# The chunk stage of a hybrid decoder trunk: cross products of the array issued beside diagonal ones

## The chip, the cores and the metric

The kernel runs on one core of a Trainium2 chip. The metric is device time in microseconds (us), lower is better. Each time is that of one whole execution, taken several times; the trace is of one further execution, recorded by the profiler.

## What is computed

Two layers over 528 tokens (16 meta tokens and 512 inputs) of width 1024, all in float32. Layer 0 mixes tokens by RWKV-7 (12 heads of 64) beside a diagonal state-space group, layer 1 by attention; each has a gated MLP. The change touches RWKV-7 alone, whose recurrence is:

```python
def rwkv7_step(state, inp):
    r_t, w_t, k_t, v_t, kk_t, ka_t = inp
    sa = jnp.einsum('bhvk,bhk->bhv', state, -kk_t)
    state = (state * w_t[:, :, None, :] + sa[..., None] * ka_t[:, :, None, :]
             + v_t[..., None] * k_t[:, :, None, :])
    return state, jnp.einsum('bhvk,bhk->bhv', state, r_t)
...
_, y = lax.scan(rwkv7_step, state0, xs)
```

## The kernel before, in words

**Tiling.** The 528 steps are cut into 9 chunks of 64 (`C`, `CHUNKS`), the last with 16 tokens. Inside a chunk the recurrence is written as products of 64x64 matrices, with one triangular inverse per head, built by doubling in 5 levels (`LEVELS`; 3 in the last chunk, `SHORT_LEVELS`). Twelve heads are six pairs `p`, two heads to a pair: one on partitions 0 to 63, one on 64 to 127. Three pairs make a group `g` (`G3`), so there are two groups; copies and masks handle a group at a time.

**Quarters of the array.** A 64x64 product uses a quarter of TensorE's 128x128 array. Input partitions choose the rows, output partitions the columns. With input and output on the same half the product is on a diagonal quarter (`for h in HEADS`), else on a cross quarter (`for h, o in CROSS`). The two products of a pair always take both diagonal or both cross quarters.

**The functions of a chunk on TensorE** (lines 864 to 980):
- `products` (864): key products of the next chunk, diagonal. For each pair two moving tiles of 128 columns and three of 64, into bank `p % 2`. Product `n` waits on `ph_out` until ScalarE has copied product `n - 2`, which had the same bank.
- `residue` (892): cross; waits on `x_up` for ScalarE's copy of XB, one per group and level.
- `corrected` (901): waits on `t_mask` for VectorE's mask; cross and diagonal products alternate (in the last level diagonal alone).
- `removed` (914) and `solved` (933): cross, once per chunk and group.
- `stepped` (944): the state step of the chunk before, five diagonal products per pair and head; waits on `rec_cp`.
- `transposed` (880): diagonal and cross alternating, sets up the inverse of the next chunk.

**The loop of one level.** Residues on TensorE, masks into TM on VectorE (`residue`, 2191), corrections on TensorE, copies into XB on ScalarE (`corrected`, 1534), and the next level's residues. Every engine runs its own queue in the order in which the code issues it, so what stands between two steps of the loop is executed between them.

**What is dealt out between.** Before, TensorE runs both residue groups, then one filler, then both corrections: the solve of the chunk before in level 0, its state step for group 0 and 1 in levels 1 and 2, key product 0 in level 2, 1 and 2 in level 3, 3 and 4 in level 4, and key product 5 after the levels. Each key product needs VectorE's masks into MQA (`products`, 2174) and ScalarE's copy into BKV (`taken`, 1517); after each third one VectorE makes AT and XB of the next chunk (`first`, 2182). A state step needs ScalarE's state copy, into the tensor ALL (`stepped`, 1555), then two VectorE operations on SS0 (`stepped`, 2197). ScalarE has each filler's copies ahead of the level's XB copies. In chunks 3 and 4 VectorE also runs eight `scans` (2205), whose results GpSimd then rotates.

Lines in the profile are those of helpers: L668 is every matrix product, L1255 every ScalarE copy, L1765 every VectorE operation on two tensors. Work is told apart by tile names. In these `SS` is SS0, `ALL` the tensor holding the keys and, on ScalarE, the target of the state copy.

Of the kernel before, what the change touches and what calls it, by code (L numbers as in the profile page):

```python
# [93 lines left out]
def decoder_trunk(nc, a, out, stages=("mix0", "ffn0", "fox", "ffn1")):  # L94
    at = plan(stages)
    ctx = ExitStack()
    with ctx:
# [568 lines left out]
        def _(pe):  # L666
# [111 lines left out]
            if "mix0" in stages:  # L778
# [85 lines left out]
                def products(c, p):  # L864

                    t = slice(C * c, C * c + C)
                    n = PAIRS * c + p
                    if n >= 2:
                        pe.wait_ge(S("ph_out"), n - 1)
                    b = p % 2  # L870
                    b_t, k_t, v_t = AA[:, p, t], RKV[:, PAIRS + p, t], RKV[:, 2 * PAIRS + p, t]
                    for i, l in enumerate((b_t, k_t)):
                        for h in HEADS:
                            mm(BK[h, b, 2 * C * i:2 * C * i + 2 * C], l[h], ALL[h, p:p + 21:20, t])
                    for i, l in enumerate((b_t, k_t, v_t)):
                        for h in HEADS:
                            x = mm(BK[h, b, 4 * C + C * i:4 * C + C * i + C], l[h], IDENT[h, h])
                    x.then_inc(S("ph"), 1)
# [13 lines left out]
                def residue(c, n, g):  # L892

                    pe.wait_ge(S(f"x_up{g}"), (LEVELS + 1) * c + n + 1)
                    for q in range(G3):
                        p = G3 * g + q
                        for h, o in CROSS:
                            x = mm(BK[o, 2 + 2 * g, C * q:C * q + C], AT[h, c % 2, p, :], XB[h, c % 2, g, 0, q, :])
                    x.then_inc(S(f"t_mm{g}"), 1)
# [14 lines left out]
                def removed(c):  # L914

                    t = slice(C * c, C * c + C)
                    for g in range(2):
# [6 lines left out]
                        for q in range(G3):  # L924
                            p = G3 * g + q
                            to = lambda o: BK[o, 6 + g, C * q:C * q + C]
                            for h, o in CROSS:
                                mm(to(o), KK[h, p, t], SS0[h, p, :], True, False)
                            for h, o in CROSS:
                                x = mm(to(o), MQA[h, c % 2, p, 1, 1, :], BKV[h, c % 2, p, 2, :], False, True)  # L930
                        x.then_inc(S(f"rec_mm{g}"), 1)

                def solved(c, levels):

                    for g in range(2):
                        pe.wait_ge(S(f"rec_cp{g}"), 3 * c + 1)
                        pe.wait_ge(S(f"x_up{g}"), (LEVELS + 1) * c + levels + 1)
                        for q in range(G3):
                            p = G3 * g + q
                            for h, o in CROSS:  # L940
                                x = mm(BK[h, 6 + g, C * (G3 + q):C * (G3 + q) + C], XB[o, c % 2, g, 1, q, :], NG[o, p, :])
                        x.then_inc(S(f"rec_mm{g}"), 1)

                def stepped(c, g, short):

                    t = slice(C * c, C * c + C)
                    pe.wait_ge(S(f"rec_cp{g}"), 3 * c + 2)
                    for q in range(G3):
                        p = G3 * g + q
                        y = lambda h: BK[h, 6 + g, C * (G3 + q):C * (G3 + q) + C]  # L950
                        o = lambda h: BK[h, 6 + g, C * q:C * q + C]
                        if not short:
                            for h in HEADS:
                                mm(o(h), BKV[h, c % 2, p, 0, :], SA[h, p, :], True, False)
                            for h in HEADS:
                                mm(o(h), BKV[h, c % 2, p, 1, :], BKV[h, c % 2, p, 2, :], False, True)
                        for h in HEADS:
                            mm(y(h), SS0[h, p, :], RKV[h, p, t], True, False)
                        for h in HEADS:
                            mm(y(h), SA[h, p, :], MQA[h, c % 2, p, 0, 0, :], False, False)  # L960
                        for h in HEADS:
                            x = mm(y(h), BKV[h, c % 2, p, 2, :], MQA[h, c % 2, p, 1, 0, :], False, True)
                    x.then_inc(S(f"rec_mm{g}"), 1)
# [20 lines left out]
                for g in range(2):  # L984
                    transposed(0, g)
                for c in range(CHUNKS):
                    short = c == CHUNKS - 1
                    levels = SHORT_LEVELS if short else LEVELS
                    ahead = {} if short else {2: (0,), 3: (1, 2), 4: (3, 4)}
                    for n in range(levels):  # L990
                        for g in range(2):
# [6 lines left out]
                        if short and n == 0:  # L998
                            kernel_taps()
# [1467 lines left out]
```

## Time and profile before

| | us |
|---|---|
| median of 3 runs | 1560.97 |
| lowest, highest | 1559.73, 1561.11 |
| span of the profiled execution | 1557.4 |
| TensorE busy in it | 1503.1 (97%) |
| VectorE busy | 871.6 (56%) |
| ScalarE busy | 696.4 (45%) |

The profiled execution itself is known by its span, first to last instruction; launch and end lie around it. Matrix products are pipelined and have modelled ends, so TensorE's busy share says where it was occupied at all, not how many of its quarters worked. The chunk stage lies between about 186 and 377 us. A 64x64 product in float32 leaves two weight loads (PEld) and two products (PE) in the trace, so a pair of heads leaves four of each.

### The profile page before, as it was taken

The numbers are of one execution on the slowest core, as the hardware profiler recorded it, in microseconds if no ns is written. First come the engines' busy times: TensorE is split into PE (matmuls) and PEld (weight loads), VectorE is DVE, ScalarE is ACT, GpSimd is POOL, SyncE is SP. The second block draws the span as 40 slices with busy tenths as digits, with TensorE's granted clock in tenths as the row PEclk, the third lists the DMA queues.
The fourth block names the chain that finished last, engine by engine and source line by source line (L and its number), as shares of the span: only waits on it lengthen the run. The fifth ranks groups of instructions, "written<-read, shape, count | busy, mean of one in ns | idle before, by whom it ended". The sixth has DMA issues, their size and how long they took to land.

```text
span 1557.4 us, 39380 instructions
## 1 busy us (share of the span) xinstructions
PE 1503.1 (97%) x16474; PEld 1414.1 (91%) x16474; DVE 871.6 (56%) x1487; ACT 696.4 (45%) x1120; POOL 118.8 (8%) x257
## 2 busy tenths in 40 slices
PE   8999998899999999999999999999899999999998
PEld 7899888888699999999999999955699999999886
DVE  5678745444656676676333444366556676666222
ACT  5556243344435444443222687376535444443111
POOL 1450294300000000000000000000000000000000
PEclk9999999999999999999999999999999999999999
DMA  5222000001033333333232233230023323333331
GB/s 157 69 65 85 22 5 4 4 5 33 21 89 94 94 88 87 94 88 109 79 93 79 72 87 85 84 112 1 9 87 95 94 85 90 94 94 106 93 93 72
DMA packets 210749, 113.67 MB, mean 73 GB/s; under 512 B 8032, under 2 KB 207410, under 8 KB 210642
## 3 DMA queue, kind: packets, MB, share of 16 engines
q1 hardware_dynamic: 210034, 109.93, 24.3%
q10 hardware_dynamic: 608, 2.16, 0.4%
q8 instruction: 85, 1.39, 0.4%
q14 instruction: 22, 0.18, 0.0%
HBM read 109.95 MB, written 2.13 MB: 72 GB/s over the span
## 4 chain that ended last, share of the span: by engine, by line
PE 90%; ACT 4%; DVE 3%; issue 2%; SPq 1%; DMA 0%; ACTq 0%; DVEq 0%
PE BK L668 87%; PE BK L1197 2%; ACT XB L1255 1%; ACT PTT L1255 1%; DVE MQA L1765 1%; SPq L398 0%; ACT BKV L1255 0%; ACT L1255 0%; DVE WLO L1765 0%; ACT ALL L1255 0%; ACT WHI L1255 0%; PE BK L1131 0%; ACT PR L1255 0%; DMA PRAW<-in_ffn_conv_b_dram 0%; DVE PB L1765 0%
## 5 line engine op out<-in xcount | busy, mean ns | idle before, releaser
L1765 DVE TENSOR_TENSOR WLO<-RAW,WHI 128x1024 fp32r<-128x1024 f32 (+1 forms) x182 | 236.2, 1298 | 135.6 <-ACT WHI L1255 134.5
L1255 ACT ACTIVATE WHI<-RAW 128x1024 fp32r<-128x1024 f32 (+1 forms) x182 | 202.7, 1113 | 222.8 <-PE BK L668 222.0
L668 PE MATMUL BK<-YNH,WLO 128*128 128x264 f32 (+1 forms) x1216 | 247.6, 285 | 0.0
L668 PE MATMUL BK<-YNH,WHI 128*128 128x264 f32 (+1 forms) x1216 | 247.0, 284 | 0.0
L668 PE MATMUL BK<-YNL,WHI 128*128 128x264 f32 (+1 forms) x1216 | 246.3, 284 | 0.0
L668 PE MATMUL BK<-XNH,WHI 128*128 128x258 f32 (+1 forms) x1056 | 216.2, 286 | 0.6 <-DVE XNL L1772 0.6
L668 PE MATMUL BK<-XNH,WLO 128*128 128x258 f32 (+1 forms) x1056 | 213.5, 284 | 0.0
L668 PE MATMUL BK<-XNL,WHI 128*128 128x258 f32 (+1 forms) x1056 | 212.9, 283 | 0.0
L668 PEld LDWEIGHTS BK<-YNH,WHI 128*128 128x128 f32 x1216 | 189.5, 189 | 0.3 <-issue 0.2
L668 PEld LDWEIGHTS BK<-YNH,WLO 128*128 128x128 f32 x1216 | 188.5, 189 | 0.0
L668 PEld LDWEIGHTS BK<-YNL,WHI 128*128 128x128 f32 x1216 | 188.0, 188 | 0.0
L668 PEld LDWEIGHTS BK<-XNH,WHI 128*128 128x128 f32 x1056 | 165.0, 189 | 1.7 <-DVE XNL L1772 0.8
L668 PEld LDWEIGHTS BK<-XNL,WHI 128*128 128x128 f32 x1056 | 163.6, 189 | 0.0
L668 PEld LDWEIGHTS BK<-XNH,WLO 128*128 128x128 f32 x1056 | 163.2, 189 | 0.0
L1772 DVE SCALAR_TENSOR_TENSOR CA<-CP,PRM,CA 128x528 f32<-128x528 f32 (+1 forms) x176 | 133.1, 757 | 13.8 <-ACT CA L1255 2.0
L668 PE MATMUL BK<-GH,WLO 128*128 128x264 f32 (+1 forms) x528 | 140.7, 320 | 0.0
L668 PE MATMUL BK<-GH,WHI 128*128 128x264 f32 (+1 forms) x528 | 140.5, 320 | 0.2 <-DVE WLO L1765 0.2
L668 PE MATMUL BK<-GL,WHI 128*128 128x264 f32 (+1 forms) x528 | 140.3, 320 | 0.0
L1765 DVE TENSOR_TENSOR CP<-BK,RST 128x528 f32<-128x528 f32 (+1 forms) x88 | 61.8, 702 | 108.6 <-PE BK L668 101.2
L668 PEld LDWEIGHTS BK<-GH,WHI 128*128 128x128 f32 x528 | 87.5, 188 | 8.1 <-issue 0.6
L668 PEld LDWEIGHTS BK<-GL,WHI 128*128 128x128 f32 x528 | 87.5, 188 | 7.7
L668 PEld LDWEIGHTS BK<-GH,WLO 128*128 128x128 f32 x528 | 87.3, 188 | 7.6
(299 smaller groups left out, 2223.2 us busy)
## 6 DMA issues: line engine op xcount, KB each, us to landing
RAW<-in_ffn_w_up_dram SPq DMA_DIRECT2D x88, 512.0 KB, 3.9
RAW<-in_ffn_w_down_dram SPq DMA_DIRECT2D x32, 704.0 KB, 4.8
RAW<-in_odd_w_in_dram SPq DMA_DIRECT2D x24, 512.0 KB, 3.8
RAW<-in_even_w_in_dram SPq DMA_DIRECT2D x22, 512.0 KB, 3.9
CB<-cum_dram SPq DMA_DIRECT2D x8, 528.0 KB, 8.3
RAW<-in_even_w_out_dram SPq DMA_DIRECT2D x8, 512.0 KB, 4.0
RAW<-in_odd_w_out_dram SPq DMA_DIRECT2D x8, 512.0 KB, 4.0
XIN<-in_x_dram ACTq DMA_DIRECT2D x4, 512.0 KB, 5.6
```

Of the source, the lines that this page charges most:

```text
L668: return pe.matmul(o, l, r, start=start, stop=stop, skip_group_check=check)
L1197: x = pe.transpose(o, PR[0:w, t % BUFS, e, k0:k1], IDENT[0:w, 0:w])
L1255: return nc.scalar.activation(o, i, f, **kw)
L1765: return nc.vector.tensor_tensor(o, x, y, op)
L1772: return nc.vector.scalar_tensor_tensor(out=o, in0=x, scalar=s, in1=y, op0=op0, op1=op1)
```

## The change

The functions on TensorE are cut into parts of one pair of heads (`product_part`, `stepped_part`) or one pair of cross products (`residue_pair`, `removed_pair`, `solved_pair`), and the main loop issues a cross pair and a diagonal part by turns. Key products are dealt to other levels: the first two parts of product 0 of a chunk are issued one chunk earlier, between the two transposes; the rest of product 0, and product 1, go with level 0, products 2 and 3 with level 3, 4 and 5 with level 4. Five parts of a state step now stand ahead of the residues of levels 1 and 2, six beside them, four behind. Group 0's removal goes into level 4. On ScalarE the state copies and most key copies stand behind the level's XB copies. On VectorE the key products move with TensorE's, and the scans to chunks 5 and 6.

The diff, cut:

```diff
...
-                def products(c, p):
+                def product_part(c, p, k):
...
-                    if n >= 2:
+                    if k == 0 and n >= 2:
                         pe.wait_ge(S("ph_out"), n - 1)
...
+                    for h in HEADS:
+                        if k < 2:
+                            x = mm(BK[h, b, 2 * C * k:2 * C * k + 2 * C], (b_t, k_t)[k][h], ALL[h, p:p + 21:20, t])
+                        else:
+                            x = mm(BK[h, b, C * (k + 2):C * (k + 3)], (b_t, k_t, v_t)[k - 2][h], IDENT[h, h])
+                    if k == 4:
+                        x.then_inc(S("ph"), 1)
+
+                def products(c, p, lo=0, hi=5):
+                    for k in range(lo, hi):
+                        product_part(c, p, k)
...
+                def residue_pair(c, n, g, q):
+
+                    if q == 0:
+                        pe.wait_ge(S(f"x_up{g}"), (LEVELS + 1) * c + n + 1)
+                    for h, o in CROSS:
+                        x = mm(BK[o, 2 + 2 * g, C * q:C * q + C], AT[h, c % 2, G3 * g + q, :], XB[h, c % 2, g, 0, q, :])
+                    if q == G3 - 1:
+                        x.then_inc(S(f"t_mm{g}"), 1)
...
-                    ahead = {} if short else {2: (0,), 3: (1, 2), 4: (3, 4)}
                     for n in range(levels):
-                        for g in range(2):
-                            residue(c, n, g)
-                        if c:
-                            if n == 0:
-                                solved(c - 1, LEVELS)
-                            elif n < 3:
-                                stepped(c - 1, n - 1, False)
...
-                        for p in ahead.get(n, ()):
-                            products(c + 1, p)
+                        if n == 0:
+                            for q in range(G3):
+                                residue_pair(c, n, 0, q)
+                                if not short:
+                                    product_part(c + 1, 0, 2 + q)
+                            for q in range(G3):
+                                residue_pair(c, n, 1, q)
+                                if not short:
+                                    product_part(c + 1, 1, q)
+                            for g, q in pairs:
+                                if c:
+                                    solved_pair(c - 1, LEVELS, g, q)
+                                if not short and g == 0 and q < 2:
+                                    product_part(c + 1, 1, 3 + q)
...
+                        elif n < 3:
+                            if c:
+                                for k in range(5):
+                                    stepped_part(c - 1, n - 1, k)
+                            for g, q in pairs:
+                                residue_pair(c, n, g, q)
+                                if c:
+                                    stepped_part(c - 1, n - 1, 5 + G3 * g + q)
+                            if c:
+                                for k in range(11, 15):
+                                    stepped_part(c - 1, n - 1, k)
+                        else:
+                            p = 2 * n - 4
+                            products(c + 1, p, 0, 2)
+                            for q in range(G3):
+                                residue_pair(c, n, 0, q)
+                                product_part(c + 1, p, 2 + q)
+                            for q in range(G3):
+                                residue_pair(c, n, 1, q)
+                                product_part(c + 1, p + 1, q)
+                            if n == 3:
+                                products(c + 1, p + 1, 3, 5)
+                            if n == 4:
+                                for q in range(G3):
+                                    removed_pair(c, 0, q)
+                                    if q < 2:
+                                        product_part(c + 1, p + 1, 3 + q)
                         for g in range(2):
                             corrected(c, n, g, n == levels - 1)
+                    for g in range(1 if not short else 0, 2):
+                        for q in range(G3):
+                            removed_pair(c, g, q)
                     if not short:
-                        products(c + 1, PAIRS - 1)
                         transposed(c + 1, 0)
-                    removed(c)
-                    if not short:
+                        if c + 2 < CHUNKS:
+                            products(c + 2, 0, 0, 2)
                         transposed(c + 1, 1)
...
```

ScalarE's loop, then VectorE's:

```diff
...
-                    ahead = {} if short else {2: (0,), 3: (1, 2), 4: (3, 4)}
+                    ahead = {} if short else {1: (0, 1), 3: (2, 3)}
...
+                        for g in range(2):
+                            corrected(c, n, g, n == levels - 1)
+                        if c and n in (1, 2):
+                            stepped(c - 1, n - 1)
                         for p in ahead.get(n, ()):
                             taken(c + 1, p)
...
-                    ahead = {} if short else {2: (0,), 3: (1, 2), 4: (3, 4)}
+                    ahead = {} if short else {1: (0, 1), 3: (2, 3), 4: (4, 5)}
                     for n in range(levels):
                         for g in range(2):
                             residue(c, n, g)
+                        for p in ahead.get(n, ()):
+                            products(c + 1, p)
+                            if p % G3 == G3 - 1:
+                                first(c + 1, p // G3)
                         if c and n in (1, 2):
                             stepped(c - 1, n - 1)
...
-                        if c in (3, 4) and n < 4:
-                            scans(4 * (c - 3) + n)
...
+                        if c in (5, 6) and n < 4:
+                            scans(4 * (c - 5) + n)
```

In the rows that follow, which show the order of issue, a product is written as output, then moving and stationary operand; xN counts equal rows, and brackets name the semaphores waited for. XB,AT is a residue; SA,BKV with BKV, ALL,SS, MQA,SA and MQA,BKV are the five products of a state step.

TensorE, level 1 of an inner chunk, from the middle of the residues, before:

```order
L668 MATMUL BK<-XB,AT 64x64 x5
L668 MATMUL BK<-XB,AT 64x64 [waits x_up1]
L668 MATMUL BK<-XB,AT 64x64 x5
L668 MATMUL BK<-SA,BKV 64x64 [waits rec_cp0]
L668 MATMUL BK<-SA,BKV 64x64
L668 MATMUL BK<-BKV 64x64 x2
L668 MATMUL BK<-ALL,SS_122 64x64 x2
```

The same place in the changed kernel:

```order
L668 MATMUL BK<-MQA,BKV 64x64 x2
L668 MATMUL BK<-XB,AT 64x64 [waits x_up0]
L668 MATMUL BK<-XB,AT 64x64
L668 MATMUL BK<-SA,BKV 64x64 x2
L668 MATMUL BK<-XB,AT 64x64 x2
L668 MATMUL BK<-BKV 64x64 x2
L668 MATMUL BK<-XB,AT 64x64 x2
L668 MATMUL BK<-ALL,SS_122 64x64 x2
L668 MATMUL BK<-XB,AT 64x64 [waits x_up1]
L668 MATMUL BK<-XB,AT 64x64
L668 MATMUL BK<-MQA,SA 64x64 x2
```

The residues stood alone ahead of the step; now the step's first five parts come first and two residue products alternate with two step products.

TensorE, the opening of level 4 before (ALL with 128 columns and IDENT,ALL are key products):

```order
L668 MATMUL BK<-XB,AT 64x64 [waits x_up0]
L668 MATMUL BK<-XB,AT 64x64 x5
L668 MATMUL BK<-XB,AT 64x64 [waits x_up1]
L668 MATMUL BK<-XB,AT 64x64 x5
L668 MATMUL BK<-ALL 64x128 [waits ph_out]
L668 MATMUL BK<-ALL 64x128 x3
L668 MATMUL BK<-IDENT,ALL 64x64 x6
```

And now:

```order
L668 MATMUL BK<-ALL 64x128 [waits ph_out]
L668 MATMUL BK<-ALL 64x128 x3
L668 MATMUL BK<-XB,AT 64x64 [waits x_up0]
L668 MATMUL BK<-XB,AT 64x64
L668 MATMUL BK<-IDENT,ALL 64x64 x2
L668 MATMUL BK<-XB,AT 64x64 x2
L668 MATMUL BK<-IDENT,ALL 64x64 x2
```

The wide key products, with their wait on `ph_out`, moved from behind the residues to ahead of them.

ScalarE, levels 1 to 3 of an inner chunk, before (ALL is the state copy, BKV a key copy):

```order
L1255 ACTIVATE ALL<-BK 128x3x64 [waits rec_mm0]
L1255 ACTIVATE XB<-BK 128x384 [waits x_mm0]
L1255 ACTIVATE XB<-BK 128x384 [waits x_mm1]
L1255 ACTIVATE ALL<-BK 128x3x64 [waits rec_mm1]
L1255 ACTIVATE BKV<-BK 128x192 [waits ph_dve,rec_mm0]
L1255 ACTIVATE XB<-BK 128x384 [waits x_mm0]
L1255 ACTIVATE XB<-BK 128x384 [waits x_mm1]
L1255 ACTIVATE BKV<-BK 128x192 [waits ph_dve,rec_mm0] x2
```

And now:

```order
L1304 ACTIVATE XB<-BK 128x384 [waits x_mm0]
L1304 ACTIVATE XB<-BK 128x384 [waits x_mm1]
L1304 ACTIVATE ALL<-BK 128x3x64 [waits rec_mm0]
L1304 ACTIVATE BKV<-BK 128x192 [waits ph_dve,rec_mm0] x2
L1304 ACTIVATE XB<-BK 128x384 [waits x_mm0]
L1304 ACTIVATE XB<-BK 128x384 [waits x_mm1]
L1304 ACTIVATE ALL<-BK 128x3x64 [waits rec_mm1]
L1304 ACTIVATE XB<-BK 128x384 [waits x_mm0]
L1304 ACTIVATE XB<-BK 128x384 [waits x_mm1]
L1304 ACTIVATE BKV<-BK 128x192 [waits ph_dve,rec_mm0]
L1304 ACTIVATE BKV<-BK 128x192 [waits ph_dve,rec_mm1]
```

The state copy of levels 1 and 2 and the key copies of level 3 moved from ahead of the two XB copies to behind them.

## Rows read from the trace of the kernel before

**Rows 1.** The page, the chain that ended last, share of the span by engine.

```profile
PE 90%; ACT 4%; DVE 3%; issue 2%; SPq 1%; DMA 0%; ACTq 0%; DVEq 0%
```

**Rows 2.** Busy time, chunks 3, 4: length, PE, PEld, DVE, ACT, POOL, PEclk, DMA, GB/s.

```profile
254.39:275.19 20.80, 18.54 (x705) 17.86 (x701) 11.34 (x32) 8.46 (x25) 0.00 (x0) 1.00 0.02 4
275.19:298.13 22.94, 19.25 (x705) 18.21 (x701) 13.38 (x32) 8.89 (x25) 6.62 (x6) 1.00 0.02 5
```

**Rows 3.** Waits of TensorE, 193 to 377 us: total us, times, longest.

```profile
PE BK L668 <- ACT XB L1255: 17.2, 38, 1.2
```

**Rows 4.** Timeline of VectorE, chunk 3: start, duration, operation, [idle before <-releaser].

```profile
255.01 0.36 DVE L1765 TENSOR_TENSOR TM<-BK,LVL 128x192 f32<-128x192 f32 x1 [1.24 <-PE BK L668]
...
258.06 0.74 DVE L1765 TENSOR_TENSOR TM<-BK,LVL 128x192 f32<-128x192 f32 x2 [1.22 <-PE BK L668]
260.38 0.35 DVE L1765 TENSOR_TENSOR SS<-SS,BK 128x192 f32<-128x192 f32 x1 [1.58 <-ACT ALL L1255]
...
261.05 0.75 DVE L2211 TENSOR_TENSOR_SCAN U<-MAG,U 128x132 f32<-128x132 f32 x2
261.71 0.59 DVE L1765 TENSOR_TENSOR TM<-BK,LVL 128x192 f32<-128x192 f32 x2
...
266.40 0.74 DVE L1765 TENSOR_TENSOR TM<-BK,LVL 128x192 f32<-128x192 f32 x2 [0.81 <-PE BK L668]
267.40 0.42 DVE L1765 TENSOR_TENSOR MQA<-BK,MQ 128x256 f32<-128x256 f32 x1 [0.26 <-PE BK L668]
268.19 0.42 DVE L1765 TENSOR_TENSOR MQA<-BK,MQ 128x256 f32<-128x256 f32 x1 [0.36 <-PE BK L668]
268.65 0.36 DVE L1765 TENSOR_TENSOR AT<-MQA,ID 128x192 f32<-128x192 f32 x1
...
270.08 0.74 DVE L1765 TENSOR_TENSOR TM<-BK,LVL 128x192 f32<-128x192 f32 x2
...
275.81 0.36 DVE L1765 TENSOR_TENSOR TM<-BK,LVL 128x192 f32<-128x192 f32 x1 [1.25 <-PE BK L668]
```

**Rows 5.** Timeline of all engines, one level of chunk 0.

```profile
197.94 0.43 PEld L668 LDWEIGHTS BK<-XB,AT 64*64 64x64 f32 x12 [0.15 <-ACT XB L1255]
...
198.55 0.36 DVE L1765 TENSOR_TENSOR TM<-BK,LVL 128x192 f32<-128x192 f32 x1 [1.48 <-PE BK L668]
...
198.97 0.14 PEld L668 LDWEIGHTS BK<-TM,XB 64*64 64x64 f32 x2
...
199.26 0.14 PEld L668 LDWEIGHTS BK<-XB,TM 64*64 64x64 f32 x2
...
199.61 1.09 ACT L1255 ACTIVATE XB<-BK 128x384 f32<-128x384 f32 x2 [1.12 <-PE BK L668]
...
200.15 0.25 PEld L668 LDWEIGHTS BK<-XB,AT 64*64 64x64 f32 x6
```

**Rows 6.** Timeline of TensorE in the state step of chunk 3's level 1.

```profile
258.29 0.28 PE L668 MATMUL BK<-ALL,SS 64*64 64x64 f32 x4
258.41 0.28 PE L668 MATMUL BK<-MQA,SA 64*64 64x64 f32 x4
```

**Rows 7.** Timeline of ScalarE, chunk 3.

```profile
256.91 0.87 ACT L1255 ACTIVATE XB<-BK 128x384 f32<-128x384 f32 x2
260.02 0.33 ACT L1255 ACTIVATE ALL<-BK 128x192 f32<-128x192 f32 x1 [2.24 <-PE BK L668]
```

**Rows 8.** Busy time by stretch at the start of chunk 0, columns as in rows 2.

```profile
193.00:195.00 2.00, 0.76 (x26) 0.76 (x28) 1.12 (x2) 0.71 (x2) 1.87 (x3) 0.81 0.00 0
195.00:197.00 2.00, 2.00 (x55) 1.85 (x48) 0.64 (x2) 0.49 (x1) 2.00 (x4) 0.50 0.00 0
```

**Rows 9.** Timeline of VectorE at the end of chunk 4.

```profile
295.03 1.41 DVE L1765 TENSOR_TENSOR AT<-MQA,ID 128x192 f32<-128x192 f32 x1
```

**Rows 10.** Timeline of TensorE in a correction of chunk 4.

```profile
281.09 0.22 PE L668 MATMUL BK<-XB,TM 64*64 64x64 f32 x2
281.48 0.21 PE L668 MATMUL BK<-TM,XB 64*64 64x64 f32 x1 [0.16 <-issue]
```

More of the change, by code:

```diff
@@ L923, in removed @@
                         pe.wait_ge(S("ph_dve"), PAIRS * c + G3 * (g + 1))
[L924 to L930, printed above, removed]
+                    p = G3 * g + q
@@ L931, in removed, with solved_pair @@
+                    to = lambda o: BK[o, 6 + g, C * q:C * q + C]
+                    for h, o in CROSS:
+                        mm(to(o), KK[h, p, t], SS0[h, p, :], True, False)
+                    for h, o in CROSS:
+                        x = mm(to(o), MQA[h, c % 2, p, 1, 1, :], BKV[h, c % 2, p, 2, :], False, True)
+                    if q == G3 - 1:
                         x.then_inc(S(f"rec_mm{g}"), 1)
-                def solved(c, levels):
-                    for g in range(2):
+                def solved_pair(c, levels, g, q):
+                    if q == 0:
@@ L936, in solved @@
                         pe.wait_ge(S(f"rec_cp{g}"), 3 * c + 1)
                         pe.wait_ge(S(f"x_up{g}"), (LEVELS + 1) * c + levels + 1)
[L938 to L941, printed above, removed]
+                    p = G3 * g + q
+                    for h, o in CROSS:
+                        x = mm(BK[h, 6 + g, C * (G3 + q):C * (G3 + q) + C], XB[o, c % 2, g, 1, q, :], NG[o, p, :])
@@ L957, in stepped @@
[L957 to L963, printed above, removed]
+                        for k in range(2, 5):
+                            stepped_part(c, g, 5 * q + k)
@@ L985, in _ @@
                     transposed(0, g)
+                products(1, 0, 0, 2)
+                pairs = [(g, q) for g in range(2) for q in range(G3)]
                 for c in range(CHUNKS):
@@ L1568, in _ @@
                     levels = SHORT_LEVELS if short else LEVELS
-                    ahead = {} if short else {2: (0,), 3: (1, 2), 4: (3, 4)}
+                    ahead = {} if short else {1: (0, 1), 3: (2, 3)}
                     for n in range(levels):
-                        if c:
-                            if n == 0:
-                                solved(c - 1)
-                            elif n < 3:
-                                stepped(c - 1, n - 1)
+                        if c and n == 0:
+                            solved(c - 1)
+                        if n == LEVELS - 1:
+                            removed(c, 0)
+                        for g in range(2):
+                            corrected(c, n, g, n == levels - 1)
+                        if c and n in (1, 2):
+                            stepped(c - 1, n - 1)
                         for p in ahead.get(n, ()):
                             taken(c + 1, p)
-                        for g in range(2):
-                            corrected(c, n, g, n == levels - 1)
+                    if short:
+                        removed(c, 0)
+                    else:
+                        taken(c + 1, 4)
+                    removed(c, 1)
                     if not short:
-                        taken(c + 1, PAIRS - 1)
                         first(c + 1, 0)
-                    removed(c)
-                    if not short:
+                        taken(c + 1, 5)
                         first(c + 1, 1)
```

72 lines of the change are left out of this document (32 added, 40 removed).

## The prediction

> **What bounds the kernel now.** I read the chain of waits first: 90% of the span is TensorE [rows 1]. The change touches only the chunk stage, some 190 us of the span, so I then read one inner chunk of it, from its first residue product to that of the next chunk: 20.80 us, TensorE busy 18.54, at full granted clock [rows 2]. In the stage TensorE waited 17.2 us for ScalarE's copies into XB [rows 3]. VectorE's masks mark the levels of that chunk: 255.01, 258.06, 261.71, 266.40, 270.08, then 275.81 in the next chunk, so five levels of 3.05, 3.65, 4.69, 3.68 and 5.73 us [rows 4]. The loop around one level is bare in chunk 0, where nothing else stands in it [rows 5]: residue starts at 197.94, mask at 198.55 (+0.61), correction at 198.97 (+0.42), ScalarE's copy at 199.61 (+0.64), next residue at 200.15 (+0.54). That is 2.21 us. Inner levels last longer because TensorE's queue puts 1.75 us of state step or 0.8 to 1.6 us of key products between residue and correction, while the residues run alone.
>
> **The unit prices.** A slot is two products of 64 columns, one per head. State-step slots follow each other every 0.117 us (258.29, 258.41) [rows 6]. A residue group is three cross slots: its 12 weight loads take 0.43 us. A correction group is three cross and three diagonal slots, alternating: its 24 loads (twelve rows of two, of which the first and the last are shown) begin at 198.97 and 199.26 and so end 0.43 us after the first began [rows 5]. So a cross slot beside a diagonal one costs nothing extra (0.12 for both). A key product takes 0.79 us (267.40 to 268.19 [rows 4]): three narrow slots and two with 128 columns, (0.79 − 0.35)/2 = 0.22 each. ScalarE's two copies per level start 0.38 apart (0.87 for both, 0.49 one); a narrow copy takes 0.33 [rows 7].
>
> **The change part by part, by a walk through one inner chunk.** Nothing is added or removed: the same products, masks and copies stand in another order. Zero is the first residue of level 1; five parts of the first group's step have already run.
> Level 1: residues at 0 and 0.38, each beside a step part, end 0.74; four parts more, to 1.21. The mask would let the correction start at 0.61 + 0.42 = 1.03, so TensorE sets 1.21; corrections end 1.91. Copies start at 1.86 and 2.24. TensorE fills the wait with five parts of the second group's step (0.59), to 2.50, past the copy's 1.86 + 0.54 = 2.40. Level 1 lasts 2.5 instead of 3.65.
> But ScalarE's state copy now stands behind both XB copies: 2.62 to 2.95. VectorE's two state operations wait for it, and the next level's mask is queued behind them: in the trace copy to first operation is 0.36 (260.02 to 260.38) and the next instruction starts 0.67 later (261.05) [rows 4, 7]. So the mask of level 2 starts at 2.62 + 0.36 + 0.67 = 3.65, not 3.11, and its correction at 4.07 where TensorE was ready at 3.71. Before, this stall lay under the step itself.
> Level 2, the same way: corrections end 4.79, copies 4.71 and 5.09, state copy 5.47, VectorE free at 6.50. TensorE's two wide key slots (0.44) fit before the copy's release: residue of level 3 at 5.25.
> Level 3: TensorE would be ready at 5.25 + 1.17 = 6.42; the mask starts at 6.50 and the correction at 6.92, ending 7.62; copies 7.56 and 7.94. Level 4 opens with the wide slots of key product 4, whose bank is free only when ScalarE has copied product 2, and that copy is queued behind both XB copies: 7.94 + 0.38 + 0.33 = 8.65. TensorE, in order, holds the residues behind it: 8.70 + 0.44 = 9.14, where the XB copy alone would have given 8.10. This new wait costs 1.04.
> Level 4: residues with key parts 0.36 + 0.56, first group's removal 0.70 (two key parts beside it), corrections 0.70 (last level: diagonal slots alone), second removal 0.70, then transposes 0.35, wide slots 0.44, transposes 0.35: 4.16. The next chunk's first copy is released by the first transposes: 3.02 + 0.64 + 0.54 = 4.20. So 4.2.
> Level 0: the second group's copy releases its residue 0.79 late (second transposes at 3.81, + 0.64 + 0.54 = 4.99); 0.79 + 0.56 + 0.70 (solve) + 0.70 (corrections) + 0.59 (five step parts) = 3.34.
> Sum: 2.50 + 2.75 + 3.89 + 4.20 + 3.34 = 16.68, against 20.80: 4.12 saved, over seven chunks (1 to 7) 28.8 us.
> Chunk 0 has no state steps and starts at half clock (0.50 [rows 8]), now with two wide key slots ahead of its residues: between 0 and 4, I take 1.0, near the low end. Chunk 8 has three levels, no key products, and ends on state copies that now come later: between 0 and 2.5, I take 0.8.
> The scans move from chunks 3 and 4, where a scan (0.66 until the next instruction, 261.05 to 261.71 [rows 4]) lay under TensorE's step, to chunks 5 and 6, behind the state operations that now hold the mask. Levels 1 and 2 of two chunks: 4 × 0.66 = 2.6 lost.
> GpSimd's rotation slows VectorE operations whose operands all lie in SBUF: in chunk 4, with GpSimd busy 6.62 us, AT took 1.41 instead of 0.36 [rows 4, 9], and the chunk 22.94 us [rows 2]. This remains, at chunk 6. New is that the second state operation (a product in SBUF) now holds the loop. Up to 1.05 each, about six of them under GpSimd's work in chunks 1 to 3 and 7: between 0 and 6.3, I take 2.5, under the middle, since not every operation is hit.
> Sum: 28.8 + 1.0 + 0.8 − 2.6 − 2.5 = 25.5. The profiled span is 1557.4, 3.6 under the median; I keep that: 1561.0 − 25.5 = **1535.5 us**.
>
> **A rule against it.** The correction's mixed loads follow each other as fast as the residue's alone [rows 5], although cross and diagonal products use the same rows of the array. The Trainium skill ("TensorE: Matmul & The Clock Gate", Part 3, The mechanism) says that weight loads overlap running products "only when row_grp differs"; a cross and a diagonal slot share row groups. By that rule a shared slot would cost two, as in the second rival. This case's trace disagrees: 24 loads in the same 0.43 us as 12.
>
> **The rivals.**
> First, fewer waits. If the state operations and the copy of key product 2 came early enough, the stalls of 0.36, 0.50 and 1.04 and the 0.43 of level 0 would go: 14.3 a chunk, 7 × 2.3 = 16 us more, and the scan and rotation costs with them: 1514. Queue order in ScalarE speaks against it; half of it gives 1525.
> Second, the slots don't overlap across instruction kinds. With 0.234 per pair the same walk gives levels of 3.2, 3.1, 4.1, 5.1 and 3.9, 19.3 a chunk: 7 × 1.5 = 10.5, less 2.5 for the rotation: 1553. The gain left is TensorE's filled waits. Against it: the alternating corrections. That the alternation isn't built is excluded by TensorE's order, shown with the change.
> Third, more stops. TensorE stood for some 0.4 us in mid-correction with no semaphore open (281.09 to 281.48, "issue" [rows 10]); the same instructions now come in four fifths of the time. Two such stops in each of seven chunks: 7 × 0.8 = 5.6, and a third wait like that of level 4 in each: another 7: up to 1548.
> Fourth, **slower**: the granted clock. It fell to 0.50 at the start of chunk 0, after TensorE had been idle for most of 193 to 195 (0.76 of 2.00 busy) [rows 8], and the walk gives TensorE about 2.4 us of waits per chunk, the longest 1.04. TensorE's work is 14.3 us a chunk; at 1.2 instead of 2.4 GHz each microsecond of it costs one more. The gain is gone when 25.5 us of work, 22% of eight chunks' 114, runs at 1.2; half of it gives 1535.5 + 57 = 1592. Against it: waits for XB of up to 1.2 us [rows 3] left the two inner chunks at 1.00 [rows 2].
>
> **How the numbers follow.** Forecast 1529 to 1542, 70%; fewer waits (1514 to 1529) 10%; more stops (1542 to 1548) 10%; no overlap (1549 to 1556) 6%; slower 4%. The range 1524 to 1548 leaves out the last two and the far half of the first rival. About 0.2%, 3 us, is what a measurement of this kernel tells from no change. Faster 0.94, same 0.02, slower 0.04.
>
> **What would show it.** In the changed profile: inner chunks of 16 to 17.5 us; levels 1 and 2 at 2.4 to 2.9; residue and step loads starting within 0.02 us of each other; before level 4 an idle TensorE of about 1 us ended by a BKV copy; VectorE's mask of levels 2 and 3 directly behind the second state operation. Wrong if inner chunks stay above 19, if residue loads beside others stretch to 0.7 us a group, or if the clock in the stage is under 0.95.

## The result, and the profile after

The changed kernel takes 1552.24 us (median of 4 runs, 1550.24 to 1552.73) where the kernel before takes 1561.04 in the same comparison: ratio 0.9939, 95% interval 0.9927 to 0.9952. That is faster by 8.8 us, not by 25.5, and outside the predicted range.

One inner chunk, from its first residue to the next chunk's, in the changed kernel; columns as in [rows 2]. The first line is chunk 3, the second chunk 4:

```profile
251.79:271.59 19.80, 14.83 (x707) 13.90 (x698) 8.50 (x24) 8.11 (x25) 0.00 (x0) 1.00 0.02 4
271.59:292.67 21.08, 15.30 (x707) 14.16 (x697) 8.14 (x24) 8.19 (x25) 0.00 (x0) 1.00 0.02 5
```

TensorE's busy time in chunk 3 fell from 18.54 to 14.83 us, 3.7 us, and the chunk became only 1.0 us shorter. The alternation did its work on the array; most of what it freed came back as idle time. What ended that idle time stands in the waits of TensorE over the chunks 1 to 7 (210.77 to 351.71 us): total us, times, longest.

```profile
PE BK L668 <- issue: 24.8, 30, 1.5
PE BK L668 <- ACT BKV L1304: 6.3, 8, 0.9
PE BK L668 <- DVE TM L1817: 2.7, 5, 0.9
PE BK L668 <- ACT XB L1304: 0.8, 4, 0.3
```

The same seven chunks before (212.49 to 361.44):

```profile
PE BK L668 <- ACT XB L1255: 15.4, 33, 1.2
...
PE BK L668 <- issue: 0.4, 2, 0.2
```

The wait for XB [rows 3] is all but gone, as meant: 0.8 us of 15.4 are left. In its place stands "issue", time in which the engine waited for nothing that the profile shows: 24.8 us, 3.5 us per chunk. (Counted on the weight loads instead of the products, the same 30 stops come to 28.6 us.) Its rows in the timeline of TensorE's weight loads, between 253.5 and 264 us, come every 3.5 to 3.7 us:

```profile
256.22 0.13 PEld L668 LDWEIGHTS BK<-ALL,SS 64*64 64x64 f32 x1 [1.26 <-issue]
259.68 0.13 PEld L668 LDWEIGHTS BK<-BKV 64*64 64x64 f32 x1 [1.05 <-issue]
263.40 0.13 PEld L668 LDWEIGHTS BK<-ALL 64*64 64x64 f32 x2 [1.32 <-issue]
```

They stop in the middle of a state step or of a key product, on no fixed instruction and with no semaphore open. That is what a queue looks like that has run empty. The DMA view of chunk 3 has the other half of it: what was moved in 40 slices of 0.5 us each, then queue, kind: packets, MB, share.

```profile
GB/s 0 0 0 0 33 0 0 0 0 0 0 33 0 0 0 0 0 0 33 0 0 0 0 0 0 33 0 0 0 0 0 0 0 33 0 0 0 0 0 0
...
q8 instruction: 5, 0.08, 1.8%
```

Five packets of 16 KB in 19.80 us, all of them instructions. The trace holds each packet's start: 254.03, 257.32, 260.84, 264.54 and 268.17 us. The three stops above end 2.2 to 2.6 us after the first three of these, and the next packet starts 1.1 to 1.2 us after each of them.

A 64x64 float32 product is four instructions in this program (two loads, two products), an inner chunk some 1400 (the view above has 707 and 698 rows of it; the expectations below count 1416 with the semaphore waits). The scratch products below show that a packet holds 256 instructions, so a chunk is 5.5 such blocks. Over the seven chunks both kernels fetch 38 blocks. Three explanations were put on record before the experiments. **Theory D** (delivery): a block comes no faster than every 3.5 us, 14 ns an instruction, and overlapped slots use one up in about half of that. **Theory W**: the slots overlap as the walk has it, and the missing gain lies in waits between engines. **Theory O**: slots of different kinds don't overlap (the prediction's second rival, whose 1553 us is nearly the time measured).

### The profile page after: what moved, and what is told of

It is laid out like the page before. It is cut to its first block, busy times and chain, and to the rows that moved or that the text cites. A ratio compares the mean times of both kernels' runs of the same rounds, so it can differ in the third digit from the quotient of the medians.

```text
span 1550.2 us, 39380 instructions
## 1 busy us (share of the span) xinstructions
PE 1475.7 (95%) x16474; PEld 1385.0 (89%) x16474; DVE 867.2 (56%) x1487; ACT 693.6 (45%) x1120; POOL 118.6 (8%) x257
## 4 chain that ended last, share of the span: by engine, by line
PE 89%; ACT 4%; issue 3%; DVE 3%; SPq 1%; DMA 0%; DVEq 0%; ACTq 0%
PE BK L668 86%; PE BK L1246 2%; ACT XB L1304 1%; ACT PTT L1304 1%; SPq L398 0%; ACT L1304 0%; DVE WLO L1817 0%; DVE SS L1817 0%; ACT ALL L1304 0%; ACT WHI L1304 0%; PE BK L1180 0%; ACT PR L1304 0%; DMA PRAW<-in_ffn_conv_b_dram 0%; DVE MQA L1817 0%; DVE TM L1817 0%
```

## Experiments

Times are given as a difference from the kernel before, worked out as 1561 us times (ratio − 1), with the ratio's interval in brackets. The changed kernel is at −9.5 [−11.4, −7.5] on this scale. Each run was compared with runs of the kernel before taken beside it, so two variants are compared by way of the kernel before.

**probe.** Behind the chunk stage of the kernel before, four blocks of scratch products, in short:

```
+ for _ in range(128): quad_64()        # 2 diagonal + 2 cross, 64 columns
+ for _ in range(128): quad_128()       # the same, 128 columns
+ with pe.Fori(0, 16): 8 x quad_64()
+ with pe.Fori(0, 4): 64 x quad_64()
```

> The kernel before, with four blocks of scratch products of IDENT added on TensorE behind the chunk stage, where nothing else runs: (1) 128 groups of four 64x64 products written out one behind the other, two on the diagonal quarters and two on the cross quarters, 64 columns each, 2048 instructions; (2) the same with 128 columns, 2048 instructions; (3) the groups of (1) as 16 turns of a loop over 8 groups; (4) as 4 turns of a loop over 64 groups (1024 instructions a turn). A slot of two 64-column products takes 0.117 us. Theory D (delivery: TensorE gets its instructions in blocks of 256, one block per 3.3 to 4.0 us, 14 ns an instruction, and stands when they are used up): (1) 27 to 31 us with a stop at every block, (2) about the same 27 to 31 us although it has twice the columns, (3) 15 us, since the 128 instructions of its body are there already; (4) the same 15 us if the body stays, 27 to 31 us if it is fetched anew each turn. Theory O (products on cross quarters don't run beside products on diagonal quarters when one is of another kind, the second rival of the prediction): (1) and (3) 30 us, (2) 55 us. If the walk of the prediction were right and nothing limited delivery: (1) 15, (2) 27 to 28, (3) and (4) 15 us.

Busy time by stretch: the blocks (1), (2), (3), then the four turns of (4). Columns as above.

```profile
381.31:407.41 26.10, 15.10 (x924) 14.11 (x927) 0.00 (x0) 0.00 (x0) 0.00 (x0) 1.00 0.09 26
407.41:436.21 28.80, 28.47 (x1035) 27.91 (x1028) 0.00 (x0) 0.00 (x0) 0.00 (x0) 1.00 0.02 5
436.21:453.93 17.72, 17.72 (x1035) 16.42 (x1025) 0.00 (x0) 0.00 (x0) 0.00 (x0) 1.00 0.00 1
453.93:466.10 12.17, 8.34 (x520) 7.86 (x512) 0.00 (x0) 0.00 (x0) 0.00 (x0) 1.00 0.02 5
466.10:473.75 7.65, 7.65 (x518) 7.56 (x513) 0.00 (x0) 0.00 (x0) 0.00 (x0) 1.00 0.00 0
473.75:481.40 7.65, 7.65 (x518) 7.57 (x515) 0.00 (x0) 0.00 (x0) 0.00 (x0) 1.00 0.00 0
481.40:488.90 7.50, 7.50 (x516) 7.50 (x512) 0.00 (x0) 0.00 (x0) 0.00 (x0) 1.00 0.00 0
```

Weight loads in block (1), and from the second turn of (4) on:

```profile
389.60 1.95 PEld L668 LDWEIGHTS BK<-IDENT 64*64 64x64 f32 x128 [1.50 <-issue]
393.06 1.95 PEld L668 LDWEIGHTS BK<-IDENT 64*64 64x64 f32 x128 [1.50 <-issue]
396.55 1.95 PEld L668 LDWEIGHTS BK<-IDENT 64*64 64x64 f32 x128 [1.53 <-issue]
400.03 1.95 PEld L668 LDWEIGHTS BK<-IDENT 64*64 64x64 f32 x128 [1.53 <-issue]
...
464.63 24.31 PEld L668 LDWEIGHTS BK<-IDENT 64*64 64x64 f32 x1625 [1.52 <-issue]
```

Written out, exactly 128 loads (256 instructions with their products) run in 1.95 us, then TensorE stands for 1.5; a period of 3.48 us (393.06, 396.55, 400.03), 13.6 ns per instruction. With twice the columns and the same instructions the block takes 28.80 instead of 26.10: the stops are almost filled. In a loop the same products take 17.72, and from the second turn of the long loop on, with 1024 instructions in its body, 7.65 per turn, 0.119 per group of four products, without a stop: those turns move nothing on the instruction queue.

The pattern is D's in all four blocks, the times are not: (1) came out just under its 27 to 31 us, (3) at 17.72 instead of 15, and for (4) the expectation was miscounted, since four turns of 64 groups are twice the products of (1), some 30 us without a stop; they took 34.97 with the first turn's fetching. Theory O, which asked 30 us for (1) and (3) and 55 for (2), falls for these products, which are all of one kind. For different kinds the changed kernel itself speaks: in level 1 of chunk 3 the 24 residue loads, each pair beside a pair of step loads, start within 0.64 us (256.34 to 256.98), where they took 0.67 alone in the kernel before (257.45 to 258.12).

The rule on row groups that the prediction quoted from the Trainium skill ("TensorE: Matmul & The Clock Gate", Part 3, The mechanism) falls too, as the prediction reads it: four products on both kinds of quarters take 0.119 us, two take 0.117. The Trainium skill ("Runtime: NRT & Kernel Launch", Instruction fetch mechanics) states the 16 KiB blocks of 256 instructions, and the trace agrees; that crossing a boundary is "mostly hidden" the trace doesn't bear out, with 1.5 us idle at each in block (1).

**split** and **split_before.** The same columns with 96 more instructions per chunk, in the changed kernel and in the one before:

```
- x = mm(BK[h, b, 2 * C * k:2 * C * k + 2 * C], (b_t, k_t)[k][h], ALL[h, p:p + 21:20, t])
+ for j in range(2):
+     x = mm(BK[h, b, C * (2 * k + j):C * (2 * k + j + 1)], (b_t, k_t)[k][h], ALL[h, p + 20 * j, t])
```

> The changed kernel with each 128-column key product issued as two of 64 columns: 24 products and so 96 more instructions per chunk, the same columns through the array (two of 64 take 0.117 us where one of 128 takes 0.107). Theory D: 96 x 14 ns = 1.35 us per chunk more, 8 to 11 us in all, and more stops of TensorE marked issue. Theories W and O: the array's time alone, 0.1 us per chunk, 0 to 1.5 us in all.

> The kernel before with each 128-column key product issued as two of 64 columns, 96 instructions more per chunk, as in the run split. Theory D: the kernel before stood just above the delivery's 1416 x 13.6 ns = 19.3 us per chunk, with 20.8; 1512 instructions need 20.6 us, so it loses less than the changed kernel did (11.4 us), 2 to 8 us, and its trace shows more stops marked issue than the 0.4 us of before. Theory W: 0.1 us of the array's time per chunk, 1 us.

Measured: split +1.9 [−0.2, +3.9], so 11.4 us behind the changed kernel, where D said 8 to 11 and W at most 1.5. All of the change's gain is undone by instructions that move no column more. Their price on TensorE was set too low, though: its busy time over the seven chunks rose by 5.4 us (table below), not by 0.1 a chunk. With that in its sum W would ask for about half of what was lost, and the three blocks more, at 3.48 us each, ask for 10.4. split_before +5.3 [+3.6, +7.0], within D's 2 to 8; but its busy time rose by 4.4, which alone would be most of the loss, so this run doesn't tell D from W. Its "issue" over the seven chunks rose from 0.4 to

```profile
PE BK L668 <- issue: 3.7, 10, 0.6
```

**fewer.** The reverse, 144 instructions fewer per chunk: three of the five parts of each key product are left out from the third chunk on, and what stands in the banks is copied instead:

```
+ if c >= 2 and k in (1, 3, 4):
+     return
```

> The changed kernel, leaving out three of the five parts of the key products from the third chunk on (the products of k with r and kk, and the turns of k and v; what was in the banks is copied instead): 36 products, 144 of 1416 instructions fewer in each of the chunks 1 to 7, most of them in slots that the alternation has made free on the array. Theory D (one block of 256 instructions in 3.48 us, 13.6 ns an instruction, as the scratch products showed): 144 x 13.6 ns = 2.0 us per chunk, 12 to 15 us less than the changed kernel. Theory W (the missing gain is lost in waits between the engines): the parts that stand alone, 0 to 0.4 us per chunk, at most 3 us.

Measured −19.4 [−21.9, −16.9], 9.8 us better than the changed kernel. D asked for 12 to 15, W for at most 3. The direction and most of the size are D's, but the run by itself doesn't decide, since the parts left out also took 6.5 us off TensorE's busy time: "issue" over the seven chunks fell from 24.8 to 16.9, and the waits on the other engines rose (BKV from 6.3, TM from 2.7, VectorE's XB from 0.7):

```profile
PE BK L668 <- issue: 16.9, 18, 1.6
PE BK L668 <- ACT BKV L1306: 7.7, 8, 1.7
PE BK L668 <- DVE TM L1819: 6.2, 7, 1.4
PE BK L668 <- DVE XB L1819: 3.2, 3, 1.5
```

With less to fetch, part of the room goes to the next waits in line, those that the walk had.

**whole** and **alt_only.** The two halves of the change, each without the other. whole keeps the new dealing and writes each group in one piece:

```
- for q in range(G3):
-     residue_pair(c, n, 0, q)
-     product_part(c + 1, p, 2 + q)
...
+ for g, q in pairs:
+     residue_pair(c, n, g, q)
+ products(c + 1, p, 2, 5)
+ products(c + 1, p + 1, 0, 5)
```

> The changed kernel with the alternation alone undone: each group of residues, key products and state products is written out whole, in the level where the change has put it; ScalarE's and VectorE's orders and the number of instructions are as in the changed kernel. Undone, 30 cross slots of residues and some of the state step lose their neighbour on the diagonal: about 33 slots of 0.117 us, 3.9 us of the array's time per inner chunk. Theory D (a chunk can't be shorter than its 1416 instructions at 14 ns, 20 us): the array's need goes from 16.7 to 20.5 us and is then as large as the delivery, so a chunk becomes 0.3 to 1.0 us longer, 2 to 7 us in all. Theory W (the slots overlap as the walk has it, and the missing gain is lost in waits between the engines): 3.9 us a chunk, 20 to 27 us longer. Theory O (no overlap between kinds): within 2 us of the changed kernel.

alt_only takes the kernel before and issues its residues beside what already stood behind them:

```
+ for i in range(6):
+     residue_pair(c, n, i // G3, i % G3)
+     for f, x in beside[i:i + 1]:
+         f(*x)
```

> The kernel before with the alternation alone: its residues are issued pair by pair beside the state or key products that already stood in the same level; ScalarE's and VectorE's orders, the levels of the key products and state steps and the number of instructions are those of before. About six slots of 0.117 us are freed in each of levels 1 to 4, 2.8 us of the array's time per inner chunk. Theory D (delivery, 1416 instructions at 13.6 ns, 19.3 us a chunk, plus the waits that it can't use): the 20.8 us can fall by 0 to 0.8 us, 0 to 6 us in all, and stops marked issue appear. Theory W (the slots overlap and nothing limits delivery): 2 to 2.8 us per chunk, 14 to 20 us.

Measured: whole −12.2 [−14.8, −9.7], alt_only −8.7 [−11.1, −6.4]. Each half alone brings what both bring together. whole was a miss for D, which had it 2 to 7 us behind the changed kernel, and far from W's 20 to 27; O's "within 2 us" fits its time, but not the trace, where TensorE's busy time differs by 15.6 us between the two. The seven chunks of every kernel but tr_after side by side (length and TensorE's busy time from the busy-time view, waits from the waits, blocks from the instruction queue). Each line is one execution; scans56_before, which takes the same time as the kernel before, is 3 us longer here, so a difference of that size says little.

| kernel | length us | TensorE busy | wait: issue | wait: ACT XB | wait: ACT BKV | blocks | us per block |
|---|---|---|---|---|---|---|---|
| before | 148.95 | 131.53 | 0.4 | 15.4 | – | 38 | 3.92 |
| alt_only | 139.49 | 119.07 | 2.6 | 15.4 | – | 38 | 3.67 |
| whole | 141.39 | 121.17 | 11.2 | 1.3 | 6.0 | 38 | 3.72 |
| changed | 140.94 | 105.53 | 24.8 | 0.8 | 6.3 | 38 | 3.71 |
| key2 | 144.18 | 107.13 | 28.7 | 0.8 | 3.8 | 38 | 3.79 |
| split | 149.58 | 110.92 | 27.4 | 1.5 | 6.1 | 41 | 3.65 |
| split_before | 155.68 | 135.94 | 3.7 | 14.3 | – | 41 | 3.80 |
| fewer | 134.83 | 99.01 | 16.9 | 1.0 | 7.7 | 34 | 3.97 |
| merged | 142.14 | 109.63 | 19.1 | 1.7 | 6.1 | 37 | 3.84 |
| combined | 137.94 | 121.84 | 7.8 | 1.7 | 3.8 | 37 | 3.73 |
| scans34 | 138.92 | 105.83 | 21.4 | 1.3 | 6.3 | 38 | 3.66 |
| scans56_before | 151.91 | 131.40 | 2.3 | 16.7 | – | 38 | 4.00 |

From whole to changed the alternation takes 15.6 us off TensorE's busy time and 13.6 come back as "issue"; the length stays. The dealing takes 14 us of XB waits away and adds 11 of "issue" and 6 of BKV. No kernel gets under 3.65 us per block. But the expectations of D were not all met: alt_only gained more than 0 to 6, with few stops.

The packets of the instruction queue, read one by one from the traces of these twelve kernels, tie the stops to the delivery. Each of the 251 stops marked "issue" on the weight loads of the seven chunks ends 1.19 to 1.60 us after a packet has landed, and the next packet starts 1.03 to 1.75 us after TensorE has gone on. No packet starts less than 3.23 us after the one before it. So behind a stop a new block isn't asked for until TensorE has gone on into the one that came, and time lost to another wait was made up by a quarter of a microsecond at most (3.23 against the probe's 3.48). That fits fewer, whose packets lie up to 5.15 us apart and which still has 16.9 us of stops, and alt_only, where 20 of 37 distances are under 3.6 us with hardly a stop: more than half of its blocks already come at the pace of the probe.

**key2.** ScalarE's copy of key pair 2 goes between the XB copies of level 3:

```
  corrected(c, n, g, n == levels - 1)
+ if g == 0 and n == 3 and not short:
+     taken(c + 1, 2)
```

> The changed kernel with one ScalarE copy moved: the copy of key pair 2 (on which TensorE waits ahead of level 4, 0.9 us in most chunks) goes between the two XB copies of level 3 instead of behind them. Theory D: the wait shrinks and the next block of instructions is waited for in its place, 0 to 2 us in all. Theory W: 0.5 to 0.9 us per chunk, 4 to 7 us faster than the changed kernel.

Measured −9.4 [−11.7, −7.0], no gain. The wait for BKV fell from 6.3 to 3.8 us and "issue" rose from 24.8 to 28.7 (table): a wait taken away is handed to the next one in line. That is D, and it disposes of the BKV wait as the cause: W asked for 4 to 7 us.

**scans34** and **scans56_before.** VectorE's eight scans put back to chunks 3 and 4, and moved alone in the kernel before:

```
- if c in (5, 6) and n < 4:
-     scans(4 * (c - 5) + n)
+ if c in (3, 4) and n < 4:
+     scans(4 * (c - 3) + n)
```

> The changed kernel with VectorE's eight scans of S5 back in chunks 3 and 4. The prediction's term for them was 2.6 us: expected by it, 2.6 us slower. Theory D: while TensorE waits for instructions a late VectorE costs less, 0 to 2 us.

> The kernel before with the eight scans moved to chunks 5 and 6, and nothing else. By the prediction's term 2.6 us faster than before; theory D sets no limit here (before stands 1.5 us a chunk over the delivery), so the same 1 to 3 us.

Measured: −12.0 [−14.4, −9.5] and +0.2 [−1.2, +1.6]. Both expectations had the prediction's term the wrong way round: it charged 2.6 us for the scans in chunks 5 and 6 of the changed kernel, so putting them back could only gain, and in the kernel before it named no gain for moving them. The second run shows that in the kernel before the place costs nothing, and that the 1 to 3 us of the expectation were wrong. The first is 2.5 us better than the changed kernel, with overlapping intervals: neither a cost of nothing nor one of 2.6 is excluded.

**tr_after** and **merged.** Two tries to need fewer instructions for the same result. merged issues three 64-column cross copies as one of 192 columns (the first half of the diff); tr_after does that too, and issues the 24 turns onto partitions 0 to 63 as transposes (the second half):

```
-     for h, o in CROSS:
-         x = mm(BK[o, 3 + 2 * g, C * (G3 + q):C * (G3 + q) + C], IDENT[h, h], XB[h, c % 2, g, 1, q, :])
+ for h, o in CROSS:
+     x = mm(BK[o, 3 + 2 * g, C * G3:2 * C * G3], IDENT[h, h],
+            XB[h, c % 2, g, 1, :, :].rearrange("p q t -> p (q t)"))
...
+ if h.start == 0:
+     return pe.transpose(o, x, IDENT[h, h])
+ return mm(o, x, IDENT[h, h])
```

> The changed kernel with fewer instructions for the same result: the 24 turns per chunk whose output lies on partitions 0 to 63 are issued as transposes (one load and one product, as the 16 transposes at line 821 show, instead of two and two), and the three cross copies of a group in the first inverse step as one product of 192 columns. 48 + 32 = 80 instructions fewer per inner chunk of 1416. Theory D: 80 x 14 ns = 1.1 us per chunk, 7 to 10 us faster than the changed kernel. Theory W: most of these lie in slots that the array gives free, 0 to 0.3 us per chunk, at most 2 us. Theory O: half of the array's time of 24 products, 0.6 us per chunk, 4 us.

> The changed kernel with the three 64-column cross copies of a group in the first inverse step issued as one of 192 columns: the same columns and the same output, 32 instructions fewer per inner chunk of 1416. Theory D: 32 x 13.6 ns = 0.44 us per chunk, 2.5 to 4 us faster than the changed kernel. Theory W: 0 to 0.5 us.

Measured: tr_after +41.7 [+39.2, +44.0], 51 us behind the changed kernel, against every theory. Its weight loads in the first inverse step of a group (line 867 is the transpose):

```profile
271.99 0.10 PEld L867 LDWEIGHTS BK<-IDENT,XB 64*64 64x64 f32 x1
272.16 0.19 PEld L668 LDWEIGHTS BK<-IDENT,XB 64*64 64x64 f32 x2
272.42 0.10 PEld L867 LDWEIGHTS BK<-IDENT,XB 64*64 64x64 f32 x1
272.59 0.19 PEld L668 LDWEIGHTS BK<-IDENT,XB 64*64 64x64 f32 x2
272.85 0.10 PEld L867 LDWEIGHTS BK<-IDENT,XB 64*64 64x64 f32 x1
```

An ordinary load starts 0.17 us behind a transpose and the next transpose 0.26 behind that: 0.43 for a pair that takes 0.117 as two products. So the run says nothing on delivery. merged is at −10.8 [−13.0, −8.7], 1.3 us better than the changed kernel, less than D's 2.5 to 4 and with overlapping intervals: inconclusive.

**combined.** whole, merged and key2 in one.

> The changed kernel without its alternation, with the merged cross copies and with the earlier copy of key pair 2: the three edits of whole, merged and key2 in one. Theory D: the 32 instructions fewer are what counts, 1 to 4 us faster than the changed kernel; theory W: the sum of a loss of 20 us and gains of 4 to 7 us, 13 us slower or more.

Measured −12.2 [−14.4, −10.1]. It is certainly faster than the kernel before; its interval overlaps the changed kernel's, so that it is better than that isn't shown. W's 13 us slower is excluded.

## Why the prediction was wrong

**What held.** The prices and the walk. Taking the stops marked "issue" on the weight loads out of each level of the changed kernel's chunks 1 to 7 leaves 2.51 to 2.61 us for level 1 (walk 2.50), 2.19 to 2.57 for level 2 in six chunks of seven (2.75), 3.07 to 4.13 for level 3 (3.89), 3.83 to 4.88 for level 4 (4.20) and 2.81 to 3.24 for level 0 (3.34). All 28.6 us of stops off the 140.94 leave 16.05 us per chunk; the walk had 16.68. The wait for a BKV copy ahead of level 4 came as described (up to 0.9, priced 1.04), residue and step loads start within 0.02 us of each other, and the clock stayed at 1.00 in all seven chunks, so that the fourth rival had no part. The prediction's own sign of being wrong came too: six of the seven chunks took more than 19 us (19.44 to 21.08).

**What failed: the stops, at nothing in the sum and at 0.8 us a chunk in the third rival.** The prediction saw the stop in mid-correction [rows 10], saw that "the same instructions now come in four fifths of the time", and then left stops out of its sum and charged two of 0.4 us per chunk in the rival alone, because that is how long the one stop shown had lasted. The stops measured 28.6 us in seven chunks, 4.1 per chunk: the whole of the 4.12 that the walk saves. The seven chunks add up so: 28.8 us forecast, 3.4 more because the chunks before average 21.28 us and not the 20.80 of chunk 3, 4.4 more because the chunks without stops are shorter than the walk's, less 28.6 of stops, is 8.0, as measured. A stop is not an event with a price; it is what is left of a block's period when TensorE has used the block up.

The row that would have warned of it stood in the trace of before: the instruction queue's own packets, 38 blocks in the seven chunks' 148.95 us, one per 3.92 us, with 256 instructions each. A walk that needs 5.5 blocks in 16.68 us, one per 3.0, should have been asked whether the queue had ever delivered that fast. In the kernel before 10 of the 37 distances between packets are under 3.6 us and none is under 3.29. That doesn't show a limit, only that nothing faster had been seen; the probe shows it, 3.48.

That the second rival's 1553 us lies within 1 us of the measured time is chance: the slots did overlap.

**Smaller terms.** The state operations held the masks of levels 2 and 3, as the walk has it, in eleven of the fourteen cases (in chunks 5 and 6 with a scan between). Chunk 2:

```profile
244.11 1.09 DVE L1817 TENSOR_TENSOR SS<-SS,PCH 128x192 f32<-128x192 f32 x1
245.12 0.61 DVE L1817 TENSOR_TENSOR TM<-BK,LVL 128x192 f32<-128x192 f32 x2
```

In chunk 3 they didn't: the second one ends at 260.17 and the mask of level 2 starts at 260.60, released by TensorE, which was the later of the two:

```profile
259.81 0.36 DVE L1817 TENSOR_TENSOR SS<-SS,PCH 128x192 f32<-128x192 f32 x1
260.60 0.71 DVE L1817 TENSOR_TENSOR TM<-BK,LVL 128x192 f32<-128x192 f32 x2 [0.43 <-PE BK L668]
```

TensorE's weight loads waited for a mask six times in the seven chunks:

```profile
PEld BK L668 <- issue: 28.6, 30, 1.6
...
PEld BK L668 <- DVE TM L1817: 3.6, 6, 1.0
```

Those 3.6 us stand against 11.1 charged: 0.36 and 0.50 per chunk, 2.6 for the scans and 2.5 for GpSimd's rotation. The two longest, 0.92 and 1.04, are in chunk 6, where a scan stands ahead of the mask; in chunk 5, with a scan too, there was none. The second state operation was lengthened in four of fourteen cases, from 0.36 us to 0.49, 0.91, 1.09 (above) and 0.86, each time in a chunk where GpSimd worked. How much of these charges would have stood without the stops isn't shown, since a stop of TensorE hides a late mask; the rotation wasn't tried by itself.

Chunk 0 and what lies ahead of it gave 1.7 us (first residue of chunk 1 at 210.77 instead of 212.49; priced 1.0). Chunk 8 lost 1.4 (351.71 to 369.05 is 17.34, before 361.44 to 377.36 is 15.92; priced a gain of 0.8), with stops of 1.4 and 0.6 us marked "issue" in it and a wait of 0.9 for a state operation of VectorE.

**What stays open.** In a plain stream the period is 3.48 us; in the chunk stage no kernel got under 3.65 on average. The packets' starts give a part of the difference, a block being asked for only after TensorE has gone on; what sets the 1 to 1.7 us until then, and the 1.2 to 1.6 us from landing to the first instruction, isn't settled by these runs. With 38 blocks at 3.48 us, an estimate of 132 us, the changed kernel's 140.94 still has some 9 us more, which these runs don't divide up. A loop over the chunks was not tried: its weight addresses would have to change from turn to turn, and no run shows whether a body of 1416 instructions would stay as one of 1024 did.

## What to carry over

When a change makes a straight-line stretch of small matrix products denser, count its instructions per microsecond and compare that with the fastest rate at which the trace shows the instruction queue delivering. No kernel of this case beat that rate, however well its slots overlapped. Idle time marked "issue" that recurs at nearly even distances, on no particular instruction and each time shortly after an instruction packet, is the sign. Two edits that each free the engine, 12.2 and 8.7 us here, didn't add once the delivery was reached: test each alone before pricing the sum.

## What the runs showed of the hardware

Straight-line code on TensorE came at 256 instructions per 3.48 us, 13.6 ns each (probe), while the instructions of groups of four 64x64 products on diagonal and cross quarters ran at 7.5 ns each out of a loop (7.65 us for 1024 instructions). In the chunk stage of twelve kernels no instruction packet started less than 3.23 us after the one before; a stop ended 1.19 to 1.60 us after a packet had landed, and the next packet started 1.03 to 1.75 us after that. A loop body of 1024 instructions was fetched once, on its first turn of 12.17 us. The short loop cost about 0.17 us per turn, an estimate: 17.72 us for 16 turns of work that takes 15.0 at 0.117 per group. A 64x64 transpose between ordinary products took 0.43 us with its neighbour instead of 0.117 (tr_after).
